# Expert blocks: the down product ahead of the row transposes and the row split

**Trace summary.** One profiled execution on the slowest core, in us unless ns is written; L12 is line 12 of the kernel. 1 busy time (PEld: TensorE's weight loads), 2 busy tenths in 40 slices (PEclk: granted clock), 3 DMA queues, 4 the chain that ended last, 5 costly groups with the idle time before them and its releaser, 6 DMA issues.

```text
span 1323.6 us, 15788 instructions
## 1 busy us (share of the span) xinstructions
PE 1230.4 (93%) x5704; PEld 939.5 (71%) x5704; DVE 838.5 (63%) x956; ACT 751.5 (57%) x890; POOL 469.2 (35%) x317
## 2 busy tenths in 40 slices
PE   2999899999999999998679999999999999999386
PEld 1777455788888888887357777777777777777265
DVE  4463224323333252434669999999999999999564
ACT  4232234521233232223448999999999999999434
POOL 2011000000000040100027778877877778775000
PEclk9999779999999999999879999999999999999689
DMA  9000201122223324362459999999999999998411
GB/s 346 20 1 0 96 0 33 64 96 96 96 96 96 96 69 154 112 247 80 174 205 374 386 378 386 378 383 384 390 391 388 381 385 378 391 385 345 162 80 48
DMA packets 91175, 283.52 MB, mean 214 GB/s; under 512 B 17408, under 2 KB 51200, under 8 KB 65408
## 3 DMA queue, kind: packets, MB, share of 16 engines
q1 hardware_dynamic: 71536, 263.73, 52.0%
q10 hardware_dynamic: 9200, 10.83, 2.4%
q0 software_dynamic: 10400, 8.42, 2.2%
HBM read 285.29 MB, written 23.33 MB: 233 GB/s over the span
## 4 chain that ended last, share of the span: by engine, by line
PE 88%; DVE 6%; ACT 3%; issue 1%; ACTq 1%; DMA 1%; POOL 0%; SPq 0%; POOLq 0%; DVEq 0%
PE bank L1543 18%; PE bank L1545 17%; PE bank L1544 17%; PE bank L1858 9%; PE bank L1862 9%; PE bank L1849 5%; PE bank L1870 4%; PE bank L1649 2%; PE bank L1648 2%; PE bank L1668 1%; PE bank L1537 1%; PE bank L1760 1%; PE bank L1660 1%; DMA y<-y_rows 1%; PE bank L1652 1%
## 5 line engine op out<-in xcount | busy, mean ns | idle before, releaser
L1315 DVE TENSOR_TENSOR gu_lo<-gu,gu_hi 128x2048 fp32r<-128x2048 f32 x130 | 292.2, 2288 | 36.3 <-ACT gu_hi L895 36.1
L895 ACT ACTIVATE gu_hi<-gu 128x2048 fp32r<-128x2048 f32 x130 | 241.8, 1910 | 0.0
L1177 DVE TENSOR_TENSOR unit_lo<-unit_raw,unit_hi 128x2048 fp32r<-128x2048 f32 (+1 forms) x36 | 80.3, 2231 | 152.9 <-ACT unit_hi L792 152.8
L588 POOL DMA_INDIRECT xg<-m_rows,idx_x x65 | 132.8, 2043 | 72.3 <-PE bank L1849 68.9
L1321 DVE TENSOR_TENSOR dn_lo<-dn,dn_hi 128x2048 fp32r<-128x2048 f32 x65 | 148.3, 2282 | 1.1 <-ACT dn_hi L930 1.1
L1858 PE MATMUL bank<-gu_hi,xs 128*128 128x512 f32 x520 | 137.1, 406 | 5.8 <-issue 4.6
L792 ACT ACTIVATE unit_hi<-unit_raw 128x2048 fp32r<-128x2048 f32 (+1 forms) x36 | 65.5, 1821 | 127.7 <-PE bank L1545 118.0
L1862 PE MATMUL bank<-gu_lo,xs 128*128 128x512 f32 x520 | 128.4, 389 | 0.0
L596 POOL COPY idx_y<-tabs 64x1 int32 (+1 forms) x65 | 124.3, 1913 | 0.0
L930 ACT ACTIVATE dn_hi<-dn 128x2048 fp32r<-128x2048 f32 x65 | 124.1, 1910 | 0.0
L582 POOL COPY idx_x<-toks 64x1 int32 (+1 forms) x65 | 106.2, 1634 | 25.2 <-DVE toks L1387 25.2
(11 more groups left out here) (326 smaller groups left out, 2355.8 us busy)
## 6 DMA issues: line engine op xcount, KB each, us to landing
gu<-in_w_e_gate_dram SPq DMA_DIRECT2D x65, 1024.0 KB, 8.7
gu<-in_w_e_up_dram SPq DMA_DIRECT2D x65, 1024.0 KB, 11.3
dn<-in_w_e_down_dram SPq DMA_DIRECT2D x65, 1024.0 KB, 6.8
unit_raw<-in_w_in_dram SPq DMA_DIRECT2D x20, 1024.0 KB, 4.9
unit_raw<-in_w_gproj_dram SPq DMA_DIRECT2D x8, 768.0 KB, 4.5
unit_raw<-in_w_mla_o_dram SPq DMA_DIRECT2D x4, 1024.0 KB, 4.5
unit_raw<-in_w_out_dram SPq DMA_DIRECT2D x4, 1024.0 KB, 4.8
wpg<-in_w_ple_gate_dram SPq DMA_DIRECT2D x4, 1024.0 KB, 11.0
```

The source lines that it names most:

```text
L588: pool.indirect_dma_start(out=xg[b][0:CAP, :], out_offset=None, in_=m_dram[:, :], in_offset=bass.IndirectOffsetOnAxis(ap=idx_x[b][:], axis=0),
L895: act.activation(gu_hi[b][:, :, c].rearrange("p r k n -> p r (k n)"), gu[u][:, :, c].rearrange("p r k n -> p r (k n)"), ACT.Copy).then_inc ...
L1315: dve.tensor_tensor(*(m[:, :, c].rearrange("p r k n -> p r (k n)") for m in (gu_lo[u], gu[u])), gu_hi[u % 2][:, :, c].rearrange("p r k n - ...
```

**Old kernel.**

- median of 3 runs: 1325.03 us (1321.28 to 1325.22)
- profiled execution: time, span: 1325.33 us, 1323.6 us
- granted TensorE clock, mean over the span: 0.962
- busy: PE, DVE, ACT, POOL: 93%, 63%, 57%, 35%
- 700 to 1150 us of the span: PE busy, clock: 450 of 450 us, 1.00
- 850 to 1000 us: DVE, ACT busy; DMA share: 140.7 and 136.6 of 150 us; 0.99
- 600 to 625 us: PE busy, clock: 23.27 of 25 us, 1.00
- 110 to 130 us: PE busy, clock: 16.93 of 20 us, 0.91
- one expert block in the middle: 8.52 us

**Task.**

```python
hdn = jax.nn.silu(xb @ w_gate[e]) * (xb @ w_up[e])    # xb: tokens x 1024, w_gate[e], w_up[e]: 1024 x 256
ys = hdn @ w_down[e]                                  # w_down[e]: 256 x 1024
```

**Change tried.** On each of the three engines that take part one step moves behind another; no operation, size or buffer changes. On TensorE `down` of e-1 comes directly behind `gate_up` of e and `turn_rows` of e+1 behind it, ahead of `fold_rows`. On ScalarE `rows_top` moves behind `down_top` and `result_out`. On VectorE `rows_rest` moves behind `down_rest`.

```diff
@@ -957,13 +957,13 @@            # ScalarE
                     ple_top(0)
                     ple_top(1)
                 product_out(e, u % 2)
-                if n != NS - 1:
-                    rows_top(e + 1, nu % 2)
                 if n == 1:
                     act.wait_ge(pp_out, 16 * NT)
                 down_top(e, u, i)
                 if n != 0:
                     result_out(e - 1, u1 % 2, 16 * (i1 * 2 + u1 // 2))
+                if n != NS - 1:
+                    rows_top(e + 1, nu % 2)
                 silu_step(e, u % 2)
 
             def ple_top(q):
@@ -1436,11 +1436,12 @@          # VectorE
                 if n != NS - 1:
                     for kh in range(2):
                         gate_up_rest(e + 1, nu, kh)
-                    rows_rest(e + 1, nu % 2)
                 else:
                     ple_rest(0)
                     ple_rest(1)
                 down_rest(e, u)
+                if n != NS - 1:
+                    rows_rest(e + 1, nu % 2)
                 if n == 0:
                     dve.wait_ge(tab_mm, 2)
...
@@ -1888,10 +1889,10 @@          # TensorE
                 ni, nu = (i, u + 1) if u + 1 < NBUF else (i + 1, 0)
                 gate_up(e, u)
+                if n != 0:
+                    down(e - 1, (u - 1) % NBUF)
                 if n != NS - 1:
                     turn_rows(e + 1, nu % 2, 16 * (ni * 2 + nu // 2 + 1))
-                if n != 0:
-                    down(e - 1, (u - 1) % NBUF)
                 fold_rows(e, u % 2)
```

**Predicted.** TensorE was taken to bound the expert blocks at 8.52 us; a second ring of 9.45 us adds 0.9 us per block, some 62 of 64 hand-overs at full effect: +56 us, 1381 us. Predicted 1380 us, range 1360 to 1396.

**Outcome.** Slower: a run takes 8.4% more time than it did.

The changed kernel takes 1435.29 us (median of 4 runs, 1432.68 to 1436.79) against 1324.78 us for the kernel before beside it: ratio 1.0838, 95% interval 1.0814 to 1.0863, 110 us slower. The profiled execution took 1432.68 us, its span is 1430.9 us, the mean granted clock 0.928 (before 0.962).

A forecast was written before the change was run, and what follows sets the result against it.

The forecast's parts named there:

- TensorE bounds the blocks: Expert blocks before the change: TensorE busy all the time at full clock from 700 to 1150 us, a block taking 8.52 us.
- the split of the rows had 0.92 us to spare under the down product: Blocks before: the next rows' split ran beside the down product and ended 0.92 us before gate/up wanted it.
- A ring over transposes, rows' top, rows' rest and gate/up: Changed blocks: transposes to gate/up cost 1.5 us against 0.85, a block at least 9.2 us; alone +43 us, 1368.
- A second ring, over down's top and rest on ScalarE and VectorE: Gate/up, result copy, down's top and rest, rows' rest, hand-overs: 9.45 us, so a block grows 0.9 us, +56 us in all.
- The clock: "I expect it to hold": TensorE in changed blocks: idle about a tenth of each block, named a risk, but the clock was expected to hold.
- The weight transfers might pace the blocks: Expert blocks, strongest way to end not slower: weight transfers, 0.99 of DMA share, set the time: 1325 us; same 0.03, faster 0.02.

**Why the prediction was wrong in size.**

The prediction said slower, 1380 us, 1360 to 1396; measured were 1435.29 us, 110 us more than before (ratio 1.0838, 1.0814 to 1.0863). The main cause is the exchange of the down product and the row transposes on TensorE. In the changed kernel the loss has two parts: 61 us by a longer ring of waits in each block, and 48 us by TensorE's clock. Made alone, with ScalarE and VectorE in their old order, the exchange gave 1427.65 us. The other two moves don't simply add to it: with ScalarE's step moved too the kernel took 1389.91 us, and with VectorE's as well, which is the whole change, 1435.29 us.

- *TensorE bounds the blocks, and the split of the rows had 0.92 us to spare under the down product.* Right: with the transposes last, only the fold covers the split, and TensorE waits for it in every block.
- *A ring over transposes, rows' top, rows' rest and gate/up of at least 9.2 us.* Right: with VectorE's order put back the blocks at full clock were 9.2 us long. With three wide products of constants in TensorE's idle time, which held the clock, that kernel took 1375.66 us, 8 us above the prediction's 1368 us for this ring alone; but these products themselves stretched its blocks to 9.28 us, which is some 4 of the 8 us (9.28 less 9.21 us, 64 times; an estimate).
- *A second ring, over down's top and rest on ScalarE and VectorE, of 9.45 us, so +56 us.* Right, nearly even in its size: 9.42 us in the trace. With the same three wide products in TensorE's idle time the clock held, the blocks stayed at 9.4 us, and the changed kernel took 1386.93 us, 61 us over before. Against the 1375.66 us above, this ring is worth at least 11 us.
- *The clock: "I expect it to hold", so nothing for it in the sum.* This step failed. It rested on two stretches of before: 23.27 us busy of 25 at clock 1.00, and 16.93 of 20 at 0.91. The prediction expected TensorE to idle for a tenth of each block; it idled for less, 0.62 us of 9.42, and the clock fell all the same. After the change TensorE was busy for 469 of 500 us and the clock was 0.91; in every second block gate/up's sixteen products ran 1.6 us longer, and the block took 11.02 us, not 9.42: 0.8 us on average, times 64 blocks 51 us, against 48 us measured by filling the idle time. Neither the sum nor the range had room for this.
- *The weight transfers might pace the blocks.* They did not: the DMA engines' share of the time fell from 0.98 to 0.84.

Why the clock fell is settled in part. A busy share does not tell it: the old order with an added wait was busy for 459 of 500 us, less than the change, in blocks of the same length, and kept 1.00. There the down product stood between transposes and fold; after the change the 64-column transposes, the fold and the idle time follow each other for 2.80 us. The length of that stretch alone does not tell it: at 2.60 us (VectorE's order put back) the clock fell in 3 of 11 blocks instead of 5 of 10, but at 2.58 us (TensorE's exchange alone) in 6 of 10. With narrow products in the idle time it still fell in 2 of 10, at 1412.16 us. In these runs the full loss came only where the idle time stood beside both transposes and fold; how the chip weighs them stays open. The Trainium skill, "TensorE: Matmul & The Clock Gate", section "A second HAM failure mode: psum-queue depth-cycling", has a kernel whose clock swings between its two levels, 1.2 and 2.4 GHz, by frequent very short idle times between groups of products. The alternation of 2.1 and 3.3 us agrees with it, at idle times of 0.62 us; the added wait in the old order, with 0.7 us or more and a full clock, shows that the idle time alone does not decide. The same page, section "Part 4: PE-mode transpose", says that products in transpose mode don't count as a busy engine in the same way. The run with six extra transposes per block is in line with it, as it won back 23 us where wide products won 48, but it does not prove it: its fillers were also smaller, and left 1.65 us of 150 idle.

**What to carry to other kernels.**

When two steps change places on the engine that bounds the kernel, ask which of them covered another engine's answer: behind the transposes stood 3.7 us of work, the down product and the fold, to cover a round trip of 1.5 us over two engines; with the fold alone 0.85 us were left. Then add up the new ring over all engines, since a step moved back on a second engine can close a longer one. Where such a ring leaves the engine short of work, look at what stands beside the idle time: here the clock held when wide products stood between the two groups of narrow ones, and when the idle time was filled with wide products. Don't infer the clock from a busy share over a long stretch.

**What the runs showed of the hardware.**

- More work made a kernel faster: three unused 128x512 products in each block took 48 us off the changed kernel, by the clock alone.
- The clock can change within a block. It was 0.70 in the 5.7 us of one gate/up and 1.00 in the stretches on both sides, and from 993.60 to 995.60 us, inside it, 0.50: the level of 1.2 GHz. So a mean of 0.91 over 500 us stands for one of two levels at a time, with eight products in 2.10 us at the full one, 2.4 GHz.
- GpSimd's busy time fell from 399 to 194 us in the same 500 us without a change to its program. Its copy of one column of 64 numbers took 2010 ns before, 196 ns after:

```profile
L596 POOL COPY idx_y<-tabs x59: 2007/2010/2013, 702.4 to 1196.3; 64x1 int32 x59
```

```profile
L596 POOL COPY idx_y<-tabs x49: 196/196/198, 706.6 to 1198.6; 64x1 int32 x49
```

Before, it began at 906.61 and ended as VectorE's rest of down's weights ended (906.30 to 908.58), an operation with two SBUF inputs; after, it began at 983.28, when VectorE worked on small tiles with one input in PSUM. With VectorE's order put back it took 1.87 us again, from 988.09 to 989.96, beside a rest of down's weights that ended at 989.92. The Trainium skill, "SBUF — State Buffer", section "SBUF: two separate sides", names a port pair that VectorE, with two SBUF inputs, and GpSimd hold in turn and for a whole instruction; the two durations agree. None of this was on the path that set the time: GpSimd has 0% of the chain in both profiles.
